# Spreading rstd by a float32 transpose, and a new order in the second input group of a decoder trunk

## The diff under test

`rs_hi`, `rs_lo`, `ident_r` and the instructions that make them go. `norm_bcast` transposes a broadcast column of `rs` itself in float32: three transposes against `ident`, in place of six matmuls. In g1, tiles 0 to 2 of the first unit (36 matmuls) run first, then the spread, then tiles 0 to 2 of the second unit (36), then the wait for `rstd_ready`, and then tile 3 of both units (24). The two units are given back (`unit_used`) at the end. Groups other than g1 keep their order.

```
             nc.gpsimd.tensor_tensor(rs[:, :], var[:, :], minus_half[:, 0:3], ALU.pow).then_inc(rs_ready, 1)
-            pool.wait_ge(rs_ready, 3 * norm + 1)
-            nc.gpsimd.tensor_copy(rs_hi[:, :], rs[:, :]).then_inc(rs_ready, 1)
-            pool.wait_ge(rs_ready, 3 * norm + 2)
-            nc.gpsimd.tensor_tensor(rs_lo[:, :], rs[:, :], rs_hi[:, :].bitcast(F32), ALU.subtract)\
-                .then_inc(rs_ready, 1)
...
         def norm_bcast(norm):
-            pe.wait_ge(rs_ready, 3 * (norm + 1))
+            pe.wait_ge(rs_ready, norm + 1)
             b = norm_bank(norm)
             for tt, (t0, n) in enumerate(TOK):
-                out = ps[:, b, 8 + t0:8 + t0 + n]
-                MM(out, rs_hi[0:n, tt:tt + 1].broadcast_to([n, P]), ident_r[0:n, 0:n], start=(tt == 0), stop=False,
-                   skip_group_check=True)
-                mm = MM(out, rs_lo[0:n, tt:tt + 1].broadcast_to([n, P]), ident_r[0:n, 0:n], start=False, stop=True,
-                        skip_group_check=True)
+                mm = TR(ps[:, b, 8 + t0:8 + t0 + n], rs[0:n, tt:tt + 1].broadcast_to([n, P]), ident[0:n, 0:n])
             mm.then_inc(bcast_done, 1)
+        def second_units(s, g):
+            def tile_of(k, tile):
+                for j in range(HC):
+                    c = HC * k + j
+                    mm = products(4 * g.set + tile, g.unit0 + k, j, tile, x_hi[:, c, :], x_lo[:, c, :],
+                                  c == 0, c == NC - 1)
+                return mm
+            pe.wait_ge(w_low, g.unit0 + 1)
+            for tile in range(GT - 1):
+                if tile == 2 and s.i == 0:
+                    pe.wait_ge(init_copied, 2)
+                tile_of(0, tile)
+            norm_bcast(2 * s.i)
+            pe.wait_ge(w_low, g.unit0 + 2)
+            for tile in range(GT - 1):
+                tile_of(1, tile)
+            pe.wait_ge(rstd_ready, s.i + 1)
+            tile_of(0, GT - 1).then_inc(unit_used, 1)
+            tile_of(1, GT - 1).then_inc(unit_used, 1)
...
+            if g is s.ins[1]:
+                second_units(s, g)
+                return
```

More of the change, by code:

```diff
@@ L174, in trunk_kernel @@
         ident = place("ident", [P, P])
-        ident_r = place("ident_r", [P, P], F32R)
         ident_b = place("ident_b", [P, P], BF16)
@@ L192, in trunk_kernel @@
         rs = place("rs", [P, 3])
-        rs_hi = place("rs_hi", [P, 3], F32R)
-        rs_lo = place("rs_lo", [P, 3], F32R)
         minus_half = place("minus_half", [P, 32])
@@ L536, in _ @@
             copy(ident_b[:, :], ident[:, :])
-            copy(ident_r[:, :], ident[:, :])
             select(tmp[:, 0, 0:P], [[-1, P]], ALU.is_ge, NEG, 0, 1)
@@ L950, in take_small @@
                 dve.wait_ge(small_loaded, 128)
-                dve.wait_ge(consts_ready, 7)
+                dve.wait_ge(consts_ready, 6)
                 V.tensor_tensor(lam_p[:, :, :], lam_in[:, 0:4:2, :], lam_in[:, 1:4:2, :], ALU.mult).then_inc(lam_summed, 1)
@@ L1396, in group_units @@
             def group_units(s, g):
-                first_of_sub, second = g is s.ins[0], g is s.ins[1]
                 if g.index >= 2:
                     pe.wait_ge(psum_drained, g.index - 1)
+                if g is s.ins[1]:
+                    second_units(s, g)
+                    return
                 for k, u in enumerate(range(g.unit0, g.end)):
                     pe.wait_ge(w_low, u + 1)
[L1403 to L1429, removed]
-                            for tile in range(g.tiles):
-                                mm = products(4 * g.set + tile, u, j, tile, x_hi[:, c, :], x_lo[:, c, :],
-                                              c == 0, c == NC - 1)
@@ new lines, in group_units @@
+                    for j in range(HC):
+                        c = HC * k + j
+                        if g is s.ins[0]:
+                            w = lambda ring, tile: ring[:, u % RING, j, tile * P:tile * P + P]
+                            out = lambda tile: ps[:, 4 * g.set + tile, 0:T]
+                            pe.wait_ge(x_high, NC * s.i + c + 1)
+                            for tile in range(g.tiles):
+                                MM(out(tile), w(w_high_ring, tile), x_hi[:, c, :], start=(c == 0), stop=False)
+                                MM(out(tile), w(w_low_ring, tile), x_hi[:, c, :], start=False, stop=False)
+                            pe.wait_ge(x_low, NC * s.i + c + 1)
+                            for tile in range(g.tiles):
+                                mm = MM(out(tile), w(w_high_ring, tile), x_lo[:, c, :], start=False,
+                                        stop=(c == NC - 1))
+                            continue
+                        for tile in range(g.tiles):
+                            mm = products(4 * g.set + tile, u, j, tile, x_hi[:, c, :], x_lo[:, c, :],
+                                          c == 0, c == NC - 1)
@@ L1450, in _ @@
             pe.wait_ge(x_updated, NC)
-            pe.wait_ge(consts_ready, 7)
+            pe.wait_ge(consts_ready, 6)
             def turn_small():
```

## The computation

```
x += 1/2 * post1(FFN1(pre1(x)));  x += post2(MIX(pre2(x)));  x += 1/2 * post3(FFN2(pre3(x)))
y = xf * lax.rsqrt(jnp.mean(xf * xf, axis=-1, keepdims=True) + EPS)
```

## The kernel as it stood

| what | value |
|---|---|
| time, median of 3 runs | 2367.83 us (2367.22 to 2368.12) |
| profiled execution, first to last instruction (span) | 2375.1 us; the profile has no other time of its own |
| PE busy, PE weight load busy | 93%, 90% |
| DVE, ACT, POOL busy | 61%, 40%, 7% |
| mean granted TensorE clock | 0.955 of full |

### Its profile

One profiled execution on the slowest core, in us unless ns is written; L12 is line 12 of the kernel. 1 busy time (PEld: TensorE's weight loads), 2 busy tenths in 40 slices (PEclk: granted clock), 3 DMA queues, 4 the chain that ended last, 5 costly groups with the idle time before them and its releaser, 6 DMA issues.

```text
span 2375.1 us, 41971 instructions
## 1 busy us (share of the span) xinstructions
PE 2213.7 (93%) x17475; PEld 2129.9 (90%) x17475; DVE 1457.4 (61%) x1727; ACT 941.8 (40%) x1111; POOL 158.0 (7%) x214
## 2 busy tenths in 40 slices
PE   7999989999999979899999999779999999998997
PEld 6999989998998945789989998468999999898997
DVE  5665866646655567366656645655664665686663
ACT  3443344444434335244344434324443444433442
POOL 3001010001001000010010001001000000101000
PEclk9999999999999989889999999979999999898998
DMA  6554445553554434245545554414554555354550
GB/s 204 177 196 142 160 144 163 185 201 125 177 195 136 161 113 142 89 142 178 188 131 178 186 188 141 143 45 127 183 189 149 166 185 187 118 178 133 185 188 28
DMA packets 286121, 370.76 MB, mean 156 GB/s; under 512 B 12247, under 2 KB 212360, under 8 KB 285924
## 3 DMA queue, kind: packets, MB, share of 16 engines
q1 hardware_dynamic: 282378, 364.57, 46.0%
q10 hardware_dynamic: 3610, 4.28, 0.5%
HBM read 364.87 MB, written 8.11 MB: 157 GB/s over the span
## 4 chain that ended last, share of the span: by engine, by line
PE 56%; DVE 5%; POOL 1%; issue 1%; ACT 0%; ACTq 0%; DVEq 0%; POOLq 0%
PE ps L1371 15%; PE ps L1373 15%; PE ps L1372 15%; PE ps L1423 1%; PE ps L1424 1%; PE ps L1427 1%; PE ps L1677 1%; POOL rs L609 1%; PE ps L1590 1%; DVE kt_dec L1176 1%; DVE probs L1123 1%; PE ps L1547 1%; PE ps L1580 1%; PE ps L1379 1%; PE ps L1390 1%
## 5 line engine op out<-in xcount | busy, mean ns | idle before, releaser
L1371 PE MATMUL ps<-x_hi,w_high_ring 128*128 128x264 f32 x3112 | 893.8, 287 | 0.0
L860 DVE TENSOR_TENSOR w_low_ring<-wstage,w_high_ring 128x2048 fp32r<-128x2048 f32 x332 | 728.4, 2228 | 262.7 <-ACT w_high_ring L630 184.2
L1373 PE MATMUL ps<-x_hi,w_low_ring 128*128 128x264 f32 x3112 | 889.2, 286 | 0.0
L1372 PE MATMUL ps<-x_lo,w_high_ring 128*128 128x264 f32 x3112 | 888.2, 285 | 0.0
L1372 PEld LDWEIGHTS ps<-x_lo,w_high_ring 128*128 128x128 f32 x3112 | 592.8, 190 | 0.0
L1371 PEld LDWEIGHTS ps<-x_hi,w_high_ring 128*128 128x128 f32 x3112 | 591.3, 190 | 0.8 <-issue 0.2
L1373 PEld LDWEIGHTS ps<-x_hi,w_low_ring 128*128 128x128 f32 x3112 | 591.5, 190 | 0.0
L1371 PE MATMUL ps<-h_hi,w_high_ring 128*128 128x264 f32 x1664 | 474.4, 285 | 4.1 <-issue 4.1
L1373 PE MATMUL ps<-h_hi,w_low_ring 128*128 128x264 f32 x1664 | 474.9, 285 | 0.0
L1372 PE MATMUL ps<-h_lo,w_high_ring 128*128 128x264 f32 x1664 | 473.2, 284 | 0.0
L630 ACT ACTIVATE w_high_ring<-wstage 128x2048 fp32r<-128x2048 f32 (+2 forms) x172 | 307.1, 1816 | 311.6 <-PE ps L1373 299.7
(11 more groups left out here) (287 smaller groups left out, 1898.5 us busy)
## 6 DMA issues: line engine op xcount, KB each, us to landing
wstage<-in_ffn_w_in_dram SPq DMA_DIRECT2D x352, 512.0 KB, 5.0
wstage<-in_ffn_w_out_dram SPq DMA_DIRECT2D x160, 512.0 KB, 4.6
wstage<-in_conv_w_in_dram SPq DMA_DIRECT2D x48, 512.0 KB, 4.9
wstage<-in_nsa_w_in_dram SPq DMA_DIRECT2D x20, 512.0 KB, 4.8
wstage<-in_ffn_w_out_dram SPq DMA_DIRECT2D x32, 256.0 KB, 3.3
wstage<-in_conv_w_out_dram SPq DMA_DIRECT2D x16, 512.0 KB, 4.8
wstage<-in_cache_nsa_dram SPq DMA_DIRECT2D x16, 512.0 KB, 4.6
wstage<-in_diff_w_in_dram SPq DMA_DIRECT2D x16, 512.0 KB, 4.9
```

The source lines that it names most:

```text
L860: V.tensor_tensor(w_low_ring[:, u % RING, 0:n, 0:cols], wstage[:, stage_of["w", u] % RING, 0:n, 0:cols], w_high_ring[:, u % RING, 0:n, 0:c ...
L1371: MM(out, wh, hi, start=first, stop=False)
L1372: MM(out, wh, lo, start=False, stop=False)
L1373: return MM(out, wl, hi, start=False, stop=last)
```

## Timing with the edit

New time over old: 0.985, so faster.

The changed kernel took 2334.24 us (median of 4 runs, 2330.66 to 2339.35), the kernel before 2367.52 us beside it. The ratio is 0.985 with a 95% interval of 0.982 to 0.988: 33 us faster.

What follows compares the result with a forecast made beforehand. PE, busy 93% of the span, bounds the kernel; time is won where it waits or runs slowly. Savings of 13.9 (way out) and 27.0 (way in) take 40.9 us off 2367.8, giving 2327 us, range 2317 to 2343.

Steps and rivals of the forecast that it cites:

- The wait ahead of the spread: Norm on the way in: PE reaches the spread at S+4.49 (S: g1's start), rstd is there at S+3.3; wait gone.
- The transpose: Norm's spread: three transposes take 0.61 us until DVE starts at full clock, 1.03 at half; saving 0.40 or 0.72.
- The four passes: Spread: true FP32 in four passes would make a 128-column transpose 0.21 us, not 0.113; sum some 5 us smaller.
- What hangs on the copy: Way in: DVE's copy later, S+5.10 (S: g1's start); g2 at S+13.48 in FFN, S+15.47 in convolution, S+12.33 in attention.
- The twelve windows: Each sublayer's stretch from g1's first matmul to g2's first: gains of 30.0 us in all.
- The convolution's longer wait brings half clock: Ahead of g2 in two convolutions: new wait of 3.14 us, counted as one fall to half clock, 3.0 us lost.
- The way out: Norm on the way out: POOL steps 0.52 and spread 0.64 saved, 1.16 in each of twelve, 13.9 us.
- From span to runs: Last step: the median lies 7.3 us below the profiled span, and the same was taken off the changed kernel's 2334.2.
- My sum: Whole kernel: 13.9 on the way out plus 27.0 on the way in, 40.9 us off the profiled 2375.1.

Runs made afterwards that it cites:

- the two series: Two timings of the changed kernel beside the kernel before: 2334.24 against 2367.52 us, then, both repeated on one chip, 2334.15 against 2374.71 us.
- Experiment 3: The changed kernel with the spread after 27 matmuls of g1, not 36: 2316.45 us, ratio 0.976 to the kernel before.
- the second traces: Profiles from repeats of the kernel before and the changed kernel, nothing edited: spans 2364.6 and 2331.9 us.
- Experiment 6: The kernel before run again, nothing edited, for a second trace: 12 runs, median 2371.15 us.
- experiment 2: The kernel before with only the float32 transposes and the shorter POOL chain, g1 in its old order: 2346.35 us, ratio 0.989.
- experiment 4: The changed kernel, with DVE making g2's first low part ahead of g0's drain in the two convolutions: 2333.57 us, ratio 0.984 to the kernel before.

## Review

### Why the prediction came out right

Forecast 2327 (2317 to 2343), measured 2334; forecast saving 40.9, measured 33 and 41 in the two series. That the second meets the forecast is in part chance: the kernel before, the same program, has a median 7.2 us higher there (2374.71 and 2367.52). By its steps:

- **The wait ahead of the spread.** Right: gone in all twelve sublayers. S+4.49 was forecast, S+4.46 measured.
- **The transpose.** Right: at full clock 0.56 us from its start to the copy, forecast 0.61, and 1.00 at half, forecast 1.03. On the way out at full clock it is 0.70, for which the forecast used the same 0.61. The four passes that the Trainium skill names (FP8 and Floating Point Precision, TensorE Precision Notes) don't show: PE's next matmul starts 0.46 us behind the first of the three transposes (1815.64 to 1816.10). Two of 0.21 would leave 0.04 for the third and the hand-over to that matmul, and the hand-over alone took 0.18 before (1852.42 to 1852.60).
- **What hangs on the copy.** Right, to 0.2 us: g2 at S+13.30 in FFN (forecast 13.48), S+15.4 in convolution (15.47), S+12.3 in attention (12.33). Experiment 3 shows that what hangs on the copy is the cause. The twelve windows lost 31.5 us from trace to trace (193.50 to 162.04), forecast 30.0; between the second traces 29.9.
- **The convolution's longer wait brings half clock.** Right in total, not in number or size: I counted one fall of 3.0, both fell for half as long, and the two cost 2.9 us together in the first trace (72.78 and 72.72 us from g2 to the power's end without half clock, 74.34 and 74.09 with it). That the total fits is luck; in the second trace it is 4.1. In FFN the wait of 1.0 us brought none. I had also read that the clock fell at the end of the idle time in all five sublayers of before. In the first sublayer and in the one convolution among them it fell 1.4 and 1.0 us behind the start of the spread.
- **The way out.** Undersized: DVE's wait fell by 16.0 us, forecast 13.9. I took over from before that the spread runs three quarters of the way toward half clock. The wait is now 1.76 us each (forecast 3.09 - 1.16 = 1.93), a quarter of the way from 1.68, all at full clock, to 1.99, all at half.
- **From span to runs.** This step was the weak one. I took the profiled execution's 7.3 us above the median for a fixed difference and the half clock in it for typical. In the changed kernel the span lies 5.3 us below the median (2328.9 and 2334.24). Experiment 6 shows that the half clock in attention, whose instructions from g2 to the power the change doesn't touch, makes 9.4 us of difference between two executions of the same kernel. So the first trace pair differs by 46.2 us (2375.1 and 2328.9) and the second by 32.7 (2364.6 and 2331.9), of which attention makes 4.1 of gain and 5.3 of loss. Both pairs hold the same windows and way out, 47.5 (31.5 + 16.0) and 46.9 us (29.9, and DVE's wait from 38.4 to 21.4). The rest goes back in pieces: the convolutions' half clock (2.9 and 4.1), and in some sublayers a longer g0. From DVE's first scaling to the next S, the eleven stretches add up to 1.5 us more in the first pair and 3.4 in the second. One of them, and the half clock in it; the kernel before, then the changed kernel:

```profile
750.40:765.83 15.43, 13.79 (x102) 13.78 (x102) 12.75 (x25) 11.99 (x20) 6.42 (x7) 0.84 0.02 3
...
748.49:755.31 6.82, 4.90 (x21) 4.72 (x22) 4.85 (x12) 3.15 (x8) 1.83 (x3) 0.50 0.01 1
```

```profile
734.89:751.63 16.74, 15.08 (x103) 15.07 (x103) 12.74 (x25) 12.35 (x20) 6.38 (x7) 0.80 0.09 20
...
735.75:742.57 6.82, 6.02 (x27) 6.05 (x28) 6.79 (x18) 4.97 (x12) 3.58 (x5) 0.50 0.00 1
```

My sum had no term for that last piece. The half clock of the way out did not go, it moved. In both traces of before it begins 0.7 to 2.6 us ahead of DVE's first scaling in all twelve sublayers, so that part of it passes while PE waits. In the changed kernel it begins behind that scaling in eight sublayers of the first trace and seven of the second, by up to 1.6 us. Here it lasts 6.82 us both times, with PE busy for 4.90 and then for 6.02 of them. Why it begins when it does stays open.

### What to carry to other kernels

When a wait on one engine is filled with other work, ask at once which chain starts behind the thing waited for, and which wait ends it: here a filler nine matmuls longer than the result needed (experiment 3) cost about 1 us in each of nine sublayers. A low-priority job on a busy engine (the filter) belongs behind everything that another engine will wait for in the next group; moving one piece ahead of it handed most of the wait on (2.9 us became 2.5). Where the runs of one kernel spread over 18 us by TensorE's clock, compare stretch by stretch between traces, and medians only with many runs of both on one chip.

### What the runs showed that was not expected

Half clock does not go by the length of one wait alone. In experiment 2 PE's waits ahead of the spread, 1.6 us each but for the first of 2.9, were followed by it in nine of twelve sublayers; in experiment 4 the waits of 2.5 us ahead of g3 were followed by it in neither convolution.

The two parts of the change stand in for each other on the way in, where both take from the same wait: in all 31 us and 27 us alone, 33 to 41 together.
